# Last sample's value pages through GpSimd into the key buffers, page numbers loaded in batches of eight, and transposed 224-place down products in a hybrid decoder step

### Which function is being tuned?

```python
past_k = [cache_k[l][page_table].reshape(nbs, past_len, H_A, 2 * DQK_A) for l in range(DEPTH)]
past_v = [cache_v[l][page_table].reshape(nbs, past_len, H_A, DV_A) for l in range(DEPTH)]
...
s = jnp.einsum('bqhmd,bkhmd->bhmqk', q, k).astype(jnp.float32) * (DQK_A ** -0.5)
p = jax.nn.softmax(s, axis=-1)
a = p[:, :, 0] - lam * p[:, :, 1]
o = jnp.einsum('bhqk,bkhd->bqhd', a.astype(v.dtype), v)
...
def _swiglu(x, w_up, w_down):
    gt, up = jnp.split(x @ w_up, 2, axis=-1)
    return (jax.nn.silu(gt) * up) @ w_down
for e in range(N_EXPERTS):
    y = y + gate_e[..., e:e + 1] * _swiglu(x, w_up[e], w_down[e])
```

### What was edited?

The last sample's eight value pages are issued by GpSimd, after all key pages, into the eight key buffers as their keys are turned; SyncE issues those of the first seven samples only. Both engines read the eight page numbers of a sample into registers ahead of its eight transfers. For a larger expert of 224 places the down products have a 128x128 tile of the weights stationary and 224 places moving, so that the result comes out with the places along the free dimension; it is copied to `yT`, transposed by TensorE in sixteen tiles, and copied again to `frow`. Other sizes keep the old form.

```diff
-                def v_pages(s, last=False):
-                    for p in range(NPG):
-                        pg = sp.value_load(pt_sb[0:1, bass.ds(s * NPG + p, 1)], min_val=0, max_val=NPOOL - 1)
-                        if last and p >= 4:
-                            sp.wait_ge(s_kt, 64 * l + 53 + p)
-                        elif l or not isinstance(s, int) or s:
+                def v_pages(s):
+                    numbers = [sp.value_load(pt_sb[0:1, bass.ds(s * NPG + p, 1)], min_val=0, max_val=NPOOL - 1) for p in range(NPG)]
+                    for p, pg in enumerate(numbers):
+                        if l or not isinstance(s, int) or s:
                             sp.wait_ge(s_vd, 64 * l + s * NPG + p - 7)
...
-                v_pages(NSEQ - 1, True)
...
                 with pool.Fori(1, NSEQ) as s:
                     pages(s)
+
+                numbers = [pool.value_load(pt_sb[0:1, bass.ds((NSEQ - 1) * NPG + p, 1)], min_val=0, max_val=NPOOL - 1) for p in range(NPG)]
+                for p, pg in enumerate(numbers):
+                    pool.wait_ge(s_kt, 64 * l + 57 + p)
+                    pool.dma_start(key_slot(p), cache_v[l, bass.ds(pg, 1)].rearrange("o k h d -> (o k) (h d)")).then_inc(s_kf[p], 16)
...
             def down_big(ci, d, i):
...
+                    if ci == 1:
+                        n = BIG_N[1]
+                        for o in range(KT):
+                            m = mm(ps[:, o // 2, 256 * (o % 2):256 * (o % 2) + n], w[:, ff_, o * P:(o + 1) * P], ff[:, f, 0:n],
+                                   start=(f == 0 and o % 2 == 0), stop=(f == FT - 1 and o % 2 == 1))
+                        continue
...
+            def turn_rows(ci, i):
+
+                if ci != 1:
+                    pe.sem_inc(s_bh, 1)
+                    return
+                pe.wait_ge(s_fr, 2 * i + 1)
+                pe.wait_ge(s_fb, 2 * i + 1)
+                for r, (r0, nr) in enumerate(BIG[1][1]):
+                    for o in range(KT):
+                        m = tr(ps[0:nr, 2 * r + o // 4, (o % 4) * P:(o % 4 + 1) * P], yT[:, o, r0:r0 + nr], ident)
+                m.then_inc(s_bh, 1)
...
             def experts(ci, cj, i):
...
                 gates(ci, cj, i)
+                turn_rows(ci, i)
                 combine(ci, cj, i)
...
-                    tail = isinstance(i, int) and i == NPAIR - 1 and n >= NPG + 4
+                    tail = isinstance(i, int) and i == NPAIR - 1 and a == 1
                     if tail:
-                        pe.wait_ge(s_vt[p // 2 - 2], 32 * (l + 1))
+                        pe.wait_ge(s_kf[p], 16 * (NSEQ + 1) * (l + 1))
                     else:
-                        pe.wait_ge(s_vf[p], 16 * (2 * g + a + 1 - (l if p >= 4 else 0)))
-                    page = kring[:, p - 4, :] if tail else vring[:, p, :]
+                        pe.wait_ge(s_vf[p], 16 * (2 * g + a + 1 - l))
+                    page = key_slot(p) if tail else vring[:, p, :]
...
                 def gate_rows(ci, cj, i):
                     act.wait_ge(*moe_done(turn_of(0, 35), i))
-                    A(frow[:, 0, :].rearrange("p (b n) -> p b n", b=2), ps[:, 0:2, :], ACT.Copy).then_inc(s_fr, 1)
+                    if ci == 1:
+                        A(yT[:, 0:4, 0:BIG_N[1]], ps[:, 0:2, :].rearrange("p b (u n) -> p (b u) n", u=2)[:, :, 0:BIG_N[1]], ACT.Copy).then_inc(s_fr, 1)
+                    else:
+                        A(frow[:, 0, :].rearrange("p (b n) -> p b n", b=2), ps[:, 0:2, :], ACT.Copy).then_inc(s_fr, 2)
...
+                    if ci == 1:
+                        act.wait_ge(s_bh, 13 * (i + 1))
+                        A(frow[:, 0, :].rearrange("p (b n) -> p b n", b=2), ps[:, 0:2, :], ACT.Copy).then_inc(s_fr, 1)
...
                 def rows(ci, cj, i):
...
+                    if ci == 1:
+                        V.tensor_copy(yT[:, 4:8, 0:BIG_N[1]], ps[:, 2:4, :].rearrange("p b (u n) -> p (b u) n", u=2)[:, :, 0:BIG_N[1]]).then_inc(s_fb, 1)
...
+                    if ci == 1:
+                        dve.wait_ge(s_bh, 13 * (i + 1))
+                        m = V.tensor_copy(frow[0:96, 1, :].rearrange("p (b n) -> p b n", b=2), ps[0:96, 2:4, :])
+                    m.then_inc(s_fb, 1 if ci == 1 else 2)
```

More of the change, by code:

```diff
@@ L302, in trunk_kernel @@
         silB = hT
+        yT = hT
         at[0] = 0
@@ L368, in trunk_kernel @@
         s_vf = [sem(f"v_page_{i}") for i in range(8)]
-        s_vt = [sem(f"last_v_page_{i}") for i in range(2)]
         s_kt = sem("k_page_transposed")
@@ L610, in _ @@
                     sp.wait_ge(s_out, 16 * 8 * l)
-                def v_pages(s, last=False):
-                    for p in range(NPG):
-                        pg = sp.value_load(pt_sb[0:1, bass.ds(s * NPG + p, 1)], min_val=0, max_val=NPOOL - 1)
-                        if last and p >= 4:
-                            sp.wait_ge(s_kt, 64 * l + 53 + p)
-                        elif l or not isinstance(s, int) or s:
+                def v_pages(s):
+                    numbers = [sp.value_load(pt_sb[0:1, bass.ds(s * NPG + p, 1)], min_val=0, max_val=NPOOL - 1) for p in range(NPG)]
+                    for p, pg in enumerate(numbers):
+                        if l or not isinstance(s, int) or s:
                             sp.wait_ge(s_vd, 64 * l + s * NPG + p - 7)
-                        home = kring[:, p - 4, :] if last and p >= 4 else vring[:, p, :]
-                        sp.dma_start(home, cache_v[l, bass.ds(pg, 1)].rearrange("o k h d -> (o k) (h d)")
-                                     ).then_inc(s_vt[p // 2 - 2] if last and p >= 4 else s_vf[p], 16)
+                        sp.dma_start(vring[:, p, :], cache_v[l, bass.ds(pg, 1)].rearrange("o k h d -> (o k) (h d)")
+                                     ).then_inc(s_vf[p], 16)
                 v_pages(0)
@@ L687, in pages @@
                 def pages(s):
-                    for p in range(NPG):
-                        pg = pool.value_load(pt_sb[0:1, bass.ds(s * NPG + p, 1)], min_val=0, max_val=NPOOL - 1)
+                    numbers = [pool.value_load(pt_sb[0:1, bass.ds(s * NPG + p, 1)], min_val=0, max_val=NPOOL - 1) for p in range(NPG)]
+                    for p, pg in enumerate(numbers):
                         if not isinstance(s, int) or s > 0 or l > 0:
@@ L944, in combine @@
                 blocks = places(ci, cj)[4]
-                pe.wait_ge(s_fr, i + 1)
-                pe.wait_ge(s_fb, i + 1)
+                pe.wait_ge(s_fr, 2 * (i + 1))
+                pe.wait_ge(s_fb, 2 * (i + 1))
                 pe.wait_ge(s_gt, 6 * (i + 1))
@@ L1123, in turn_key @@
                     g = NPAIR * l + i
-                    pe.wait_ge(s_kf[n % 8], 16 * (2 * g + n // 8 + 1))
+                    pe.wait_ge(s_kf[n % 8], 16 * (2 * g + n // 8 + 1 + l))
                     if not (l == 0 and isinstance(i, int) and i == 0 and n < 2):
@@ L1859, in silu_big @@
                         else:
-                            act.wait_ge(s_bh, 12 * i + 2 * c + 1)
+                            act.wait_ge(s_bh, 13 * i + 2 * c + 1)
                         A(silB[:, 0:nt, t0:t0 + n], ps[:, 0:nt // 2, :].rearrange("p b (u n) -> p (b u) n", u=2)[:, :, 0:n], ACT.Silu
@@ L2365, in ff_big @@
                         else:
-                            dve.wait_ge(s_bh, 12 * i + 2 * c + 2)
+                            dve.wait_ge(s_bh, 13 * i + 2 * c + 2)
                         V.tensor_tensor(ff[:, 4 * c:4 * c + nt, t0:t0 + n], silB[:, 0:nt, t0:t0 + n],
@@ L2389, in rows @@
                     dve.wait_ge(*moe_done(turn_of(0, 35), i))
+                    if ci == 1:
+                        V.tensor_copy(yT[:, 4:8, 0:BIG_N[1]], ps[:, 2:4, :].rearrange("p b (u n) -> p (b u) n", u=2)[:, :, 0:BIG_N[1]]).then_inc(s_fb, 1)
                     for r, (r0, nr) in enumerate(BIG[ci][1]):
-                        if r > 0:
+                        if r > 0 and ci != 1:
                             V.tensor_copy(frow[0:nr, r, :].rearrange("p (b n) -> p b n", b=2), ps[0:nr, 2 * r:2 * r + 2, :])
@@ L2399, in rows @@
                             m = V.tensor_copy(frow[p0:p0 + M, rb, n * g:n * (g + 1)], ps[M * g:M * (g + 1), 7, 0:n])
-                    m.then_inc(s_fb, 1)
+                    if ci == 1:
+                        dve.wait_ge(s_bh, 13 * (i + 1))
+                        m = V.tensor_copy(frow[0:96, 1, :].rearrange("p (b n) -> p b n", b=2), ps[0:96, 2:4, :])
+                    m.then_inc(s_fb, 1 if ci == 1 else 2)
                 def experts(ci, cj, i, eb, es):
```

### What did one profiled run look like?

One profiled execution on the slowest core, in us unless ns is written; L12 is line 12 of the kernel. 1 busy time (PEld: TensorE's weight loads), 2 busy tenths in 40 slices (PEclk: granted clock), 3 DMA queues, 4 the chain that ended last, 5 costly groups with the idle time before them and its releaser, 6 DMA issues.

```text
span 2340.6 us, 34608 instructions
## 1 busy us (share of the span) xinstructions
PE 2148.2 (92%) x14077; PEld 1550.0 (66%) x14077; DVE 470.0 (20%) x1111; ACT 384.6 (16%) x806; POOL 90.2 (4%) x166
## 2 busy tenths in 40 slices
PE   8997979899999989988889879999999999979996
PEld 5763658666776757635587669954899468738743
DVE  2234115521000033332165230000000010010002
ACT  2114522211000031145222210000000000000002
POOL 0000310000000000003100000000000000000000
PEclk9999979999999999999799979999999999999998
DMA  8536881532333233368801048787587759997991
GB/s 305 157 109 256 280 283 70 185 126 72 126 126 113 88 96 120 126 242 303 272 1 70 8 175 297 261 303 255 181 299 273 276 197 397 394 363 279 350 398 75
DMA packets 217520, 486.07 MB, mean 208 GB/s; under 512 B 15072, under 2 KB 94636, under 8 KB 211218
## 3 DMA queue, kind: packets, MB, share of 16 engines
q1 hardware_dynamic: 203570, 437.10, 52.6%
q0 software_dynamic: 13792, 46.74, 6.1%
HBM read 474.81 MB, written 8.98 MB: 207 GB/s over the span
## 4 chain that ended last, share of the span: by engine, by line
PE 77%; DVE 7%; DMA 5%; ACT 4%; issue 3%; SPq 1%; POOL 0%; POOLq 0%; DVEq 0%; ACTq 0%
PE ps L760 20%; PE ps L839 17%; PE ps L906 9%; PE ps L803 4%; PE ps L876 3%; PE ps L1129 2%; PE ps L926 2%; PE ps L1046 2%; PE ps L819 2%; DMA ring<-in_moe_w_down_dram 2%; PE ps L950 2%; DMA ring<-in_moe_w_up_dram 2%; PE ps L744 1%; PE ps L1147 1%; PE ps L735 1%
## 5 line engine op out<-in xcount | busy, mean ns | idle before, releaser
L839 PE MATMUL ps<-region,ring 128*128 128x224 f32 (+1 forms) x2816 | 435.8, 315 | 6.9 <-DMA ring<-in_moe_w_up_dram 6.9
L839 PEld LDWEIGHTS ps<-region,ring 128*128 128x128 f32 x2816 | 423.7, 191 | 27.2 <-issue 27.1
L760 PE MATMUL ps<-hT,ring 128*128 128x320 f32 x1472 | 398.6, 434 | 5.3 <-ACT hT L1540 5.3
L760 PEld LDWEIGHTS ps<-hT,ring 128*128 128x128 f32 x1472 | 280.4, 191 | 122.6 <-ACT hT L1540 5.9
L906 PE MATMUL ps<-ring,big 128*128 128x512 f32 (+1 forms) x528 | 233.0, 597 | 7.1 <-DMA ring<-in_moe_w_down_dram 7.1
L906 PEld LDWEIGHTS ps<-ring,big 128*128 128x128 f32 (+1 forms) x528 | 93.6, 181 | 138.2 <-issue 129.5
L2367 DVE TENSOR_TENSOR big<-hT,ps 128x896 f32<-128x896 f32 (+3 forms) x24 | 19.8, 826 | 496.3 <-PE ps L839 496.3
L803 PE MATMUL ps<-big,ring 128*128 128x320 f32 x352 | 95.3, 433 | 1.0 <-DVE big L2338 1.0
L876 PE MATMUL ps<-ring,region 128*32 128x256 f32 (+2 forms) x960 | 86.8, 418 | 0.0
L803 PEld LDWEIGHTS ps<-big,ring 128*128 128x128 f32 x352 | 66.8, 190 | 29.2 <-DVE big L2338 1.5
L1679 ACT ACTIVATE region<-ps 128x512 f32<-128x512 f32 x128 | 75.7, 596 | 58.3 <-PE ps L1129 58.1
(11 more groups left out here) (389 smaller groups left out, 2062.9 us busy)
## 6 DMA issues: line engine op xcount, KB each, us to landing
ring<-in_moe_w_up_dram SPq DMA_DIRECT2D x144, 1024.0 KB, 7.9
ring<-in_moe_w_down_dram SPq DMA_DIRECT2D x80, 1024.0 KB, 9.4
ring<-in_ada_w_dram SPq DMA_DIRECT2D x48, 1024.0 KB, 6.9
region<-in_cache_v_dram SPq DMA_DIRECT2D x128, 256.0 KB, 5.1
ring<-in_w_in_dram SPq DMA_DIRECT2D x28, 1024.0 KB, 5.4
ring<-in_moe_w_up_dram SPq DMA_DIRECT2D x32, 768.0 KB, 5.6
ring<-in_dense_w_up_dram SPq DMA_DIRECT2D x22, 1024.0 KB, 5.1
region<-in_cache_k_dram POOLq DMA_DIRECT2D x64, 256.0 KB, 3.8
```

Of the source, the lines that this page charges most:

```text
L760: m = mm(ps[:, b + o, 0:n], w[:, k, o * P:(o + 1) * P], rhs[:, k, 0:n], start=(first and k == 0), stop=(last and k == nk - 1))
L839: m = mm(ps[:, 2 * part + t // 2, 256 * (t % 2):256 * (t % 2) + n], w[:, kk, t * P:(t + 1) * P], XE[:, k, t0:t0 + n], start=(k == 0 and t ...
```

### How fast was the old version?

| what | value |
|---|---|
| median of three executions | 2339.41 us |
| the profiled execution's own time | 2342.24 us |
| its span | 2340.6 us |
| TensorE matmul busy | 2148.2 us (92%) |
| TensorE weight load busy | 1550.0 us (66%) |
| VectorE, ScalarE, GpSimd busy | 470.0, 384.6, 90.2 us |
| mean granted clock of TensorE | 0.961 |
| DMA over the span | 486.07 MB, mean 208 GB/s |

### What did the forecast say?

The prediction took TensorE to bound the kernel at both places of the change, with weight DMA keeping up at the down products. 2339.4 - 12 (down products) - 14 (value pages) = 2313 us, lowered to 2312 for more page waits; range 2299 to 2325.

### What happened to the run time?

New time over old: 0.9889, so faster.

The changed kernel took 2314.82 us (median of four executions, 2306.91 to 2320.89) beside 2341.38 us before (the three executions of the table and one more): ratio 0.9889, 95% interval 0.9867 to 0.9911. Timed again with six executions it took 2309.84 us beside 2339.81 us, ratio 0.9876 (0.9854 to 0.9899); the two intervals overlap. The profiled execution is the slowest of the first four; its span is 2319.2 us, against 2340.6.

A forecast was written before the change was run, and what follows sets the result against it.

The forecast's parts named there:

- Down products, forecast 12 us: Down products of the two 224-place pairs: 9.9 us less a pair, transposes and copy back, net about 6.2, 12 in two.
- the term for the second copy: After the 224-place down products: the copy to token rows, about 1.2 us, returns to the path.
- Value pages, forecast 14 us: Value-page waits on TensorE, 25.5 us in all: 14 of them were to go.
- 5.7 us a layer at the end: Last sixteen value pages of a layer: 15 us should become about 9.3, so nearly 5.7 us a layer goes.
- 2.6 us of earlier waits through the batches: Earlier value-page waits: some were also to go when page numbers are read in batches, within the 14 us.
- price of a page, 0.54 us: Value pages in layer 0: without waits a page was to take 1.08/2 = 0.54 us on TensorE.
- Batches of page numbers: Page numbers read in batches, ahead of the transfers: some earlier waits of a page were to go too.
- the strongest way to the other side: Page reads delay each sample's first transfer, 1.5 us on sixteen samples; transposed rows eat down gain: 2345 us; no own chance.
- The other half of that rival: Down products: transposed rows add a serial chain that eats the down gain, part of the 2345 us case; no own chance.
- The gains stay: After each attention tail: what follows starts earlier and is not held by another engine, so the gain stays.

### Why was the prediction right, and where it was not?

The forecast was 2312 us in a range of 2299 to 2325, and faster. The kernel took 2314.82 us, and 2309.84 when timed again, ratios 0.9889 and 0.9876 to before. The cause is two gains of about the same size that add up: the transposed down products alone gave ratio 0.9938 (14.5 us), and moving the last sample's value pages to GpSimd and the key buffers alone gave 0.9941 (13.8 us). Their product is 0.9879, the whole change within its interval. The batches of page numbers, the third part, gave no gain that can be seen.

- **Down products, forecast 12 us.** The mechanism held: fewer columns streamed, less what the transposes back cost. A down stage of 224 places was said to fall to 67.8 us and took 68.2, at full clock and with no wait for weights. It saved 8.9 us, not 9.9, since the old stage had been put at 77.7 us and was 77.1, and it gave back 1.8 us, not 3.6. The sixteen transposes took 1.9 us, not 2.4; the second copy was to cost 1.2 us and cost next to nothing, since TensorE had waited 1.30 us for a copy at the same place before, and the new wait of 1.36 us replaced it. Net 7.1 us a pair, 14.3 in two. (The forecast's own terms, 9.9 - 2.4 - 1.2, make 6.3 us a pair, not 6.2.) Mis-sized was above all the term for the second copy, counted as if that place had been free of waits.
- **Value pages, forecast 14 us.** The size was nearly right, in part by luck. It was to be waits alone: 5.7 us a layer at the end, and 2.6 us of earlier waits through the batches. With only the pages moved, the last stretch (the last pair's value pages and the filler products behind them, whose result nothing reads) fell from 23.7 to 16.6 us in layer 0 and from 24.8 to 16.1 in layer 1. Of these 15.8 us, waits for pages were 4.7 and 6.1, 10.8 in all, close to the 11.4 of the forecast. They went because one queue had set the pace: in the old kernel SyncE issued 18 pages in 20.95 us, 1.16 us each and without a wait for a buffer, while a page landed 3.0 us after its issue. The other 5.0 us are for the most part TensorE's clock, a term that the forecast did not have and that stood in for the 2.6 us of the batches, which did not come. In the old kernel the clock stayed at the half level from 328 to about 351 us, across a stretch broken by waits; with the pages moved it was back at full clock by 340 us, and the same twelve filler products took 2.92 us and not 4.19. The forecast took its price of a page, 0.54 us, from this half-clock stretch (at full clock four pages in a row took 1.06 us, 0.27 each) and so left out that the clock itself could return earlier. It does not always: in one trace of the whole change it returned only at about 350 us, in another by 339. The Trainium skill, "TensorE: Matmul & The Clock Gate", section "HAM oscillation — how this bites in real kernels", describes waits for transfers between short bursts of matmuls that leave each burst on a cold clock; these traces agree, with 0.50 granted across the broken stretch and 1.00 after the unbroken one.
- **Batches of page numbers, forecast as a help.** This step failed. The batches alone gave ratio 1.0006 (0.9989 to 1.0022), no gain over 0.11%. In the whole change SyncE sat from 322.2 to 328.3 us reading numbers while a buffer was free from 323.1, and TensorE then waited 2.5 us for that page. The Trainium skill, "DMA: Bandwidth & Descriptors", section "Latency and other measured facts", gives a floor of about 600 ns for a `tensor_load`, which is what such a read is; the gap here, 6.1 us for eight, makes 0.77 us each by estimate, above that floor. With SyncE reading one number at a time that wait was 1.11 us, and for ScalarE. So the delay named in the forecast as the strongest way to the other side was real; it came nowhere near the 1.5 us on each of sixteen samples that made its 2345 us. With SyncE reading one at a time the kernel took 2311.15 us beside 2309.84, so no cost of the batches is shown. The other half of that rival, a serial chain of transposed rows that eats the down gain, was the 1.8 us a pair above.
- **The gains stay.** Held. With the pages alone, the two last-pair stretches (15.8 us) make up the difference of the spans (15.7): the trace was 2.3 us ahead before the first of them and lost that again between the two. With the down products alone the two later expert pairs, each counted from the combine of the pair before to its own, took 189.4 and 208.6 us, against 189.5 and 208.2 before, so they kept what the first two had gained.

### What carries over to other kernels?

Before a run of matmuls is priced from rows, look at the granted clock of those rows: a stretch broken by waits may be running at half clock, and then removing the waits can also speed up the work that follows. Where TensorE waits for transfers, look at the queue that issues them: if it issues without a break and the DMA share is below full, the queue is the limit, and a second one can help, as here. When the places outnumber 128 but leave the second block part full, compare columns streamed: 8 tiles of 224 columns beat 4 of 512, less the transposes back. Registers read in one lump hold back the first transfer behind them; in the time of this kernel that gave no gain and no cost that could be seen.

### What did the runs show of the hardware that was not expected?

The same program left two traces 12 us apart, 2319.2 and 2307.3 us, with mean granted clocks of 0.960 and 0.967. By 2 x (1 - clock) x span, TensorE was at its half level for about 186 us in one and 152 in the other, an estimate of up to 17 us of work. The slower of the two had the fewer waits for value pages (15.0 us against 18.4), so the time went with the half-clock stretches and not with the sum of those waits. The 22 executions of the old kernel that were timed beside the first experiments lean the same way: the fastest took 2329.17 us at a mean clock of 0.968, the slowest 2347.61 at 0.959.

Twice the weight loads cost nothing visible: in the new down products the loads are busy for 66.10 of the matmuls' 68.19 us, against 30.57 of 77.13 before, and the stage still ran at the pace of its columns: 0.438 us for a record of 512 columns before (77.13/176) and 0.194 us for one of 224 now (68.19/352), 0.86 ns a column both times.
